# Pre-norm scaling of layer 1 moved from psum eviction to the input rows, and the order of two steps in the RWKV turn

## The edit

`hT` is now written once, by VectorE (`input_rows`), as `xT` times the norm's weight times `inv2`, quarter by quarter behind the residual; ScalarE's pass over the rows and VectorE's later multiplication by `inv2` go. The statistics of the new rows are computed ahead of the residual. The low-rank results and the memory queries are evicted by ScalarE as plain copies (the queries with a constant scale). The thresholds of `h_out` follow. In the turn, `diagonals()` moves ahead of the last two steps of the preparation, the product with `i64` and the reduction that signals `prepared`.

```diff
--- before.py
+++ after.py
@@ -498,7 +498,7 @@
                 pair(j, "vrkv", vunit[:, j, :], f"v1_full{j}")
             sp.wait_ge(sem("p_done"), M_LORA + 2)
             unit(I["wqm1"], 1, 0)
-            sp.wait_ge(sem("h_out"), 16)
+            sp.wait_ge(sem("h_out"), 12)
             for j in range(2):
                 pair(j, "s0", s0[:, j, :], f"s0_full{j}")
             sp.wait_ge(sem("p_done"), M_QM1 + 4)
@@ -979,8 +979,6 @@
                         pe.wait_ge(sem(f"r_full{b}"), 16 * ((o + 2) // 2 + 1))
                     if n % 4 == 0:
                         pe.wait_ge(sem("p_free"), m + 1)
-                    if o == -2 and t == 0:
-                        pe.wait_ge(sem("h_out"), 12 + n + 1)
                     for k in range(4 * (n % 4), 4 * (n % 4) + 4):
                         last = mm(psum[:, m % 2, 0:T], w[:, k, t * P:(t + 1) * P], hT[:, k, :],
                                   start=(k == 0), stop=(k == KT - 1))
@@ -1438,19 +1436,18 @@
                 output_tile(0, M_WO0 + n, n)
             act.wait_ge(sem("n_ms"), 3)
             ac(rsx, inv2, ACT.Sqrt).then_inc(sem("n_rt"), 1)
-
-            for c in range(4):
-                act.wait_ge(sem("x_new"), c + 1)
-                for k in range(4 * c, 4 * c + 4):
-                    last = ac(hT[:, k, :], xT[:, k, :], ACT.Copy, scale=gpre(1)[:, k:k + 1])
-                last.then_inc(sem("h_out"), 1)
             act.wait_ge(sem("n_ms"), 4)
             ac(inv2, inv2, ACT.Sqrt).then_inc(sem("n_rt"), 1)
             act.wait_ge(sem("stored_kv"), 32 * FH // 2)
             act.wait_ge(sem("stored_mem"), 64)
+            act.wait_ge(sem("lr_free"), 1)
+            for t in range(2):
+                tile_out(None, 2, M_LORA + t, pb[0:LORA, t, 1:T + 1], T, width=LORA)
             act.wait_ge(sem("lr_s"), 1)
             ac(wlT[0:LORA, 0, :], sx[0:LORA, 0, :], ACT.Tanh)
             ac(wlT[0:LORA, 1, :], sx[0:LORA, 1, :], ACT.Copy).then_inc(sem("lr_out"), 1)
+            for t in range(4):
+                tile_out(None, 4, M_QM1 + t, qT1[:, t, :], T, scale=SCALE)
 
             def turn_of(o):
                 fill, prepare, solve, late = (0 <= n < RP for n in (o + 2, o + 1, o, o - 1))
@@ -1630,6 +1627,12 @@
                 for k in range(KT):
                     last = stt(dst[:, k, 0:n], src[:, k, 0:n], g[:, k:k + 1], buf[:, 0:n], ALU.mult, ALU.mult)
                 last.then_inc(sem("n_out"), 1)
+
+            def input_rows(c, g, buf):
+
+                for k in range(4 * c, 4 * c + 4):
+                    last = stt(hT[:, k, :], xT[:, k, :], g[:, k:k + 1], buf, ALU.mult, ALU.mult)
+                last.then_inc(sem("h_out"), 1)
 
             def largest_score(o, causal, nm_):
                 dve.wait_ge(sem("at_s"), o + 1)
@@ -1957,14 +1960,19 @@
             ch.do(tt(prx, inv2, B[:, 0:T], ALU.mult))
             ch.do(tt(prx, prx, Xp[:, 0:T], ALU.add))
             dve.wait_ge(sem("n_rt"), 3)
-            for c in range(4):
-                residual(c, rsx).then_inc(sem("x_new"), 1)
             ch.do(tt(accx, rsx, Wp[:, 0:T], ALU.mult))
             ch.do(stt(prx, accx, 2.0, prx, ALU.mult, ALU.add))
             ch.do(ts(prx, prx, 0.0, 1.0 / D, ALU.max, ALU.mult))
             ch.do(ts(inv2, prx, RMS_EPS, None, ALU.add))
             v_.reciprocal(inv2, inv2).then_inc(sem("n_ms"), 1)
+            for c in range(4):
+                ch.do(residual(c, rsx))
+                if c == 0:
+                    dve.wait_ge(sem("n_rt"), 4)
+                input_rows(c, gpre(1), inv2)
+
             ch.do(v_.memset(pb[:, :, 0:1], 0.0))
+            dve.sem_inc(sem("lr_free"), 1)
 
             def shift(x, rows_, p_, prev, mu, dst):
 
@@ -1975,22 +1983,11 @@
                 ch.do(stt(sx[0:rows_, x, :], df[0:rows_, :], mu, cur, ALU.mult, ALU.add))
                 return v_.tensor_copy(dst, p_[:, NPR:T + 1])
 
-
-            dve.wait_ge(sem("n_rt"), 4)
-            for t in range(2):
-                dve.wait_ge(sem("p_done"), M_LORA + t + 1)
-                tt(pb[0:LORA, t, 1:T + 1], psum[0:LORA, (M_LORA + t) % 2, 0:T], inv2[0:LORA], ALU.mult).then_inc(sem("p_free"), 1)
             dve.wait_ge(sem("p_free"), M_LORA + 2 + 2)
             v_.memset(shout[:, SHT - 2:SHT, :], 0.0)
             for x in range(2):
                 last = shift(x, LORA, pb[:, x, :], shL[0:LORA, x, :], muL[0:LORA, x:x + 1], shout[0:LORA, SHT - 2 + x, :])
             last.then_inc(sem("lr_s"), 1)
-            for t in range(4):
-                dve.wait_ge(sem("p_done"), M_QM1 + t + 1)
-                stt(qT1[:, t, :], psum[:, (M_QM1 + t) % 2, 0:T], SCALE, inv2, ALU.mult, ALU.mult).then_inc(sem("p_free"), 1)
-            for c in range(4):
-                rows4 = hT[:, 4 * c:4 * c + 4, :]
-                tt(rows4, rows4, inv2.unsqueeze(1).to_broadcast([P, 4, T]), ALU.mult).then_inc(sem("h_out"), 1)
             dve.wait_ge(sem("lr_out"), 1)
             dve.wait_ge(sem("p_free"), M_QM1 + 4 + 2)
             for h in range(MH):
@@ -2153,10 +2150,10 @@
                     dve.wait_ge(sem("ss_out"), o + 2)
                     tt(zt, s3, bs(r), ALU.mult).then_inc(sem("z_in"), 1)
                     blocks()
+                    diagonals()
                     dve.wait_ge(sem("z_y"), 2 * (o + 1) + 2)
                     ch.do(tt(x3(Z[:, 1, :]), x3(B), i64, ALU.mult))
                     v_.tensor_reduce(ys[:, a, :], x3(Z[:, 1, :]), AX.X, ALU.add).then_inc(sem("prepared"), 1)
-                    diagonals()
                 else:
                     scaled_state()
                 if solve:
```

## What the kernel has to compute

```python
def rmsnorm(x, g):
    y = xf * lax.rsqrt(jnp.mean(xf * xf, axis=-1, keepdims=True) + RMS_EPS)
    return y * g

def rwkv_layer(x, ...):
    h = rmsnorm(x, g_pre)
    p_shift, q_mem, gate = jnp.split(h @ w_in, RWKV_SPLITS, axis=-1)   # r, k, v, decay lora, iclr lora
    prev = jnp.concatenate([shift_prev, p_shift[:, :-1]], axis=1)
    s = p_shift + (prev - p_shift) * mu
    r, k, v, wl, al = jnp.split(s, SHIFT_SPLITS, axis=-1)
    w = -softplus(-(w0 + tanh(wl) @ w_w2)) - 0.5
    a = sigmoid(a0 + al @ w_a2)
    ...                                 # kk = normalised k * k_k, k_mod from k, a
    y, wkv = wkv_recurrence(r_h, decay, k_mod, v_h, kk, a, wkv0)
    ...                                 # group norm of y, plus bonus
    o_mem = memory_attend(q_mem, mem_k, mem_v)
    out = gated_output(o_tok, o_mem, gate, w_o)
    return x + rmsnorm(out, g_post), (wkv, p_shift[:, -1:])
```

## Baseline

| | |
|---|---|
| median of 3 runs | 1845.59 us (1843.46 to 1850.45) |
| profiled execution | 1850.45 us, span 1848.5 us |
| PE busy | 1699.3 us (92%) |
| DVE busy | 964.1 us (52%) |
| ACT busy | 382.6 us (21%) |
| mean granted TensorE clock | 0.962 |
| layer 1 starts with the low-rank projection | at 983.3 us |
| RWKV turns | about 1060 to 1600 us, some 46 us each |
| residual of one quarter on DVE (L1879, L1880) | 1.25 + 1.26 us |
| reciprocal of the second statistic (L1966) | 1.80 us |
| PE waits for DVE's L2166, the copy before the group norm, 1100 to 1660 us | 10.1 us |

### Its profile

One profiled execution on the slowest core, in us unless ns is written; L12 is line 12 of the kernel. 1 busy time (PEld: TensorE's weight loads), 2 busy tenths in 40 slices (PEclk: granted clock), 3 DMA queues, 4 the chain that ended last, 5 costly groups with the idle time before them and its releaser, 6 DMA issues.

```text
span 1848.5 us, 25965 instructions
## 1 busy us (share of the span) xinstructions
PE 1699.3 (92%) x8786; PEld 1290.5 (70%) x8786; DVE 964.1 (52%) x4836; ACT 382.6 (21%) x964; POOL 161.5 (9%) x295
## 2 busy tenths in 40 slices
PE   8998978898889889997998989999999998999996
PEld 6867745566656656665886867777777776678885
DVE  4336647656564655422334367777777776431103
ACT  2010112111121212121102233333333333221011
POOL 0001111222112222211000000000000000020000
PEclk9999989998989999998999999999999999999998
DMA  9239999999999999976435142222222214364331
GB/s 367 98 125 400 376 422 361 416 415 418 420 355 412 418 416 416 365 268 224 155 126 234 36 153 95 95 95 95 100 96 95 95 27 153 103 244 171 137 137 47
DMA packets 103636, 424.30 MB, mean 230 GB/s; under 512 B 42028, under 2 KB 48080, under 8 KB 93776
## 3 DMA queue, kind: packets, MB, share of 16 engines
q0 software_dynamic: 41680, 218.91, 29.8%
q1 hardware_dynamic: 53400, 189.64, 27.4%
q10 hardware_dynamic: 8424, 14.10, 2.1%
HBM read 409.74 MB, written 12.87 MB: 229 GB/s over the span
## 4 chain that ended last, share of the span: by engine, by line
PE 58%; DMA 20%; DVE 11%; ACT 3%; issue 3%; SPq 2%; POOLq 1%; POOL 0%; ACTq 0%; DVEq 0%
PE psum L631 13%; PE psum L683 13%; PE psum L620 10%; DMA kvr<-in_cv 8%; DMA kvr<-in_ck 6%; PE psum L985 4%; PE psum L857 3%; SPq L512 2%; PE psum L669 2%; DVE kmT L2088 2%; DVE kvr L1727 1%; DVE kmT L2086 1%; DMA kmT<-solved_t 1%; PE psum L1071 1%; DMA near<-wring 1%
## 5 line engine op out<-in xcount | busy, mean ns | idle before, releaser
L1727 DVE CUSTOM_DVE_ANT_0 kvr<-kvr,arena 128x128 f32<-128x128 f32 x1536 | 334.7, 286 | 161.6 <-DMA kvr<-in_ck 161.4
L631 PE MATMUL psum<-hT,wring 128*128 128x264 f32 x1408 | 347.2, 402 | 0.0
L631 PEld LDWEIGHTS psum<-hT,wring 128*128 128x128 f32 x1408 | 271.1, 197 | 81.6 <-issue 29.8
L985 PE MATMUL psum<-hT,kvr 128*128 128x264 f32 x1152 | 285.4, 395 | 1.8 <-DVE hT L1993 1.8
L985 PEld LDWEIGHTS psum<-hT,kvr 128*128 128x128 f32 x1152 | 215.4, 193 | 44.3 <-issue 8.9
L857 PE MATMUL psum<-kvr,arena 128*32 128x384 f32 x1024 | 116.1, 528 | 44.0 <-DMA kvr<-in_cv 40.9
L683 PE MATMUL psum<-hT,kvr 128*128 128x264 f32 x512 | 124.1, 399 | 4.6 <-DMA kvr<-in_wg 4.6
L1727 DVE DVE_READ_ACCUMULATOR2_ANT arena<- 128x1 f32 x1536 | 125.0, 81 | 0.0
L631 PE MATMUL psum<-gT,wring 128*128 128x256 f32 x512 | 120.5, 392 | 0.0
L620 PE MATMUL psum<-gT,wring 128*128 128x264 f32 x512 | 115.7, 390 | 0.8 <-DVE gT L1947 0.8
L631 PEld LDWEIGHTS psum<-gT,wring 128*128 128x128 f32 x512 | 98.1, 195 | 24.5 <-issue 10.8
(11 more groups left out here) (387 smaller groups left out, 1979.6 us busy)
## 6 DMA issues: line engine op xcount, KB each, us to landing
kvr<-in_ck POOLq DMA_DIRECT2D x128, 768.0 KB, 12.8
kvr<-in_cv POOLq DMA_DIRECT2D x128, 768.0 KB, 13.5
kvr<-in_wrkv SPq DMA_DIRECT2D x12, 3072.0 KB, 13.6
wring<-in_wkv SPq DMA_DIRECT2D x12, 2048.0 KB, 11.9
wring<-in_wm SPq DMA_DIRECT2D x8, 2048.0 KB, 11.8
wring<-in_wg SPq DMA_DIRECT2D x8, 2048.0 KB, 11.8
wring<-in_wo SPq DMA_DIRECT2D x8, 2048.0 KB, 8.1
kvr<-in_wg SPq DMA_DIRECT2D x8, 2048.0 KB, 9.5
```

The lines of the kernel that those rows point to most:

```text
L631: last = mm(psum[:, m % 2, 0:n], w[:, k, t * P:(t + 1) * P], rhs[:, k, 0:n], start=(k == 0), stop=(k == KT - 1))
L985: last = mm(psum[:, m % 2, 0:T], w[:, k, t * P:(t + 1) * P], hT[:, k, :], start=(k == 0), stop=(k == KT - 1))
L1727: last = v_.tensor_tensor_reduce(page, page, qb[:, n % 2, h * P:(h + 1) * P], 1.0, 0.0, ALU.mult, ALU.add, S[:, n % 2, j * FH + h:j * FH + ...
```

## A guess before measuring

TensorE, nearly saturated inside a turn, was taken to wait for VectorE and a DMA at turn boundaries. Terms 2.8 + 17.6 + 2 + 7 = 29 us, shaded a little: 1873 us, range 1858 to 1888.

## Timing with the edit

Change in run time: +1.4%.

The changed kernel takes 1873.7 us (median of 4 runs, 1868.6 to 1874.6), the kernel before 1847.6 us in the same comparison: ratio 1.0137, 95% interval 1.0108 to 1.0166. It is slower by 26 us.

What follows compares the result with a forecast made beforehand.

Steps and rivals of the forecast that it cites:

- The start of layer 1: First low-rank projection behind layer 0: 4.6 us lost to late rows, 1.78 us regained, net +2.8 us.
- rows scaled late: Start of layer 1: low-rank projection waits for fully scaled rows; first matmul 983.3 to 986.8, end 999.1 to 1003.7, +4.6 us.
- a wait that goes: Start of layer 1: the 1.78 us that TensorE waited for the late scaling disappears.
- the quarter: Start of layer 1: each quarter of rows costs VectorE about 4.4 us, residual 2.5 plus four scalings of 0.43, against 3.6 of matmuls.
- The turns: Boundaries between RWKV turns: 17.6 us over 11 turns, 2 us for the first turn, 7 us from a lower clock.
- shaded off: Whole sum of 29 us: reduced a little, as turns where TensorE arrives late absorb part, giving 1873 us.
- 1.6 us a turn: Turn boundary: 1.4 us more on VectorE and a later low-rank pair (0.9 us), taken as 1.6 us, 17.6 over 11 turns.
- 2 us for the first: First turn: 2 us more, as two projection parts also slide behind.
- 7 us of clock: Turn boundaries: granted clock falls behind a longer wait, 1.3 us each in about half of the turns, 7 us more.
- VectorE's 3.17 us wait: Turn boundary, kernel before: product and 0.69 us reduction ran inside VectorE's 3.17 us wait for the solved blocks.
- The strongest case against: Turn boundaries: TensorE arrives so late that the new order costs nothing; only 1.8 us gained, 1844 us; within 0.5% 0.07, faster 0.03.

## Looking back

### Why the prediction was right, and which of its terms were off

**The main cause.** The change lets VectorE run a product (0.68 us) and a reduction (0.69 us) after the step `diagonals` of each RWKV turn instead of before it. Before it they were free: VectorE still waits some 3.2 us behind them for the solved blocks to come back by DMA, and 4.5 us without them. After it they lie on the loop of the turn: the group norm's first matmul starts 3.7 us or more behind the start of `diagonals` instead of 1.76 us, the low-rank pair is released later too, and TensorE waits 34.0 us at the heads of eleven turns instead of 12.7. With this reordering alone the kernel took 1871.5 us against 1845.8; with the rest of the change alone, the scaling of the input rows, it took 1845.6. The whole change took 1873.7 against 1847.6 us, and 1873 had been forecast.

**The start of layer 1: right in its mechanism, too dear.** The forecast was +4.6 us for rows scaled late and -1.8 us for a wait that goes, +2.8 us net. In the profiles it was +3.4 and -1.9, about +1.5 us, and no difference in the times (ratio 1.0001, interval 0.9983 to 1.0019, which does not exclude the 2.8 us either). The mis-sized term is the quarter: VectorE delivered one in 4.2 us (1.26 + 1.26 + 1.71 us, starts overlapping a little), not 4.4, and the first matmul came 3.2 us later, not 3.5. As a quarter's matmuls take only 3.6 us at full clock, the arrival of the last quarter set the end.

**The turns: right in sum, not in its parts.** 26.6 us had been forecast between the first and the last of the turn boundaries (of the whole, about 2 us were then shaded off), and 26.2 us were found. The forecast had 19.6 us of waiting (1.6 us a turn and 2 us for the first) and 7 us of clock, from half of the turns. Measured over the eleven periods and the same 2563 matmul instructions, TensorE was idle 16.2 us longer (37.2 against 21.0 us) and busy 10.0 us longer (481.4 against 471.4 us). At the boundaries themselves the waiting was sized nearly right: 34.0 against 12.7 us, 21.3 us more. What the forecast had not seen is that other waits would shrink, 3.3 us of it the wait for the gate weights at the end of the turns (4.6 to 1.3 us). The clock was taken 3 us too small. The errors cancelled, and that the sum came out within 1 us is luck. One reading was loose: the product and the reduction had not run inside VectorE's 3.17 us wait but just ahead of it; the conclusion, that they were free there, stands.

**Why the clock cost more than was forecast.** The forecast let the clock fall in half of the turns, at 1.3 us a fall. It fell in nine of the ten turn heads from turn 1 on, where TensorE had waited 2.0 to 3.5 us, and at the first head behind a wait of 7.0 us. Among turns 1 to 9 one head stayed at full clock, and it gives the price. In busy time by stretch, for 7.5 us of the head of a turn where the clock fell and of the one where it did not (columns PE, PEld, DVE, ACT, POOL, then granted clock, DMA share, GB/s):

```profile
1186.20:1193.70 7.50, 6.31 (x21) 5.16 (x22) 7.10 (x22) 3.42 (x4) 0.00 (x0) 0.77 0.76 271
1373.26:1380.76 7.50, 6.31 (x29) 5.38 (x30) 7.10 (x22) 4.12 (x6) 0.00 (x0) 1.00 0.78 283
```

The busy time is the same, 6.31 us, but 21 matmul instructions were done in it instead of 29. From the low-rank pair to the second group norm matmul the full-clock head took 5.86 us, seven others 7.55 and one 9.03: 1.7 us a fall, and 3.2 us once. In the kernel before, the head of a turn lost its clock in three of eleven, one of them behind the 4.6 us wait for the gate weights. With idle matmuls in the wait, at a clock of 0.99, the periods took 503.4 instead of 514.2 us and the kernel 1865.7 instead of 1873.7. The Trainium skill, on the page "TensorE: Matmul & The Clock Gate", section "What's actually happening", says that a clock gate lets TensorE run at 1.2 or at 2.4 GHz, by how busy it has been recently. By that, the 0.77 above is a mean over a stretch in both states. The trace agrees: cut into stretches of 5 us, the periods have none below 0.50; the stretch behind the 7.0 us wait (below) has just that, and behind another head two successive stretches have 0.68 and then 1.00.

```profile
1095.00:1100.00 5.00, 5.00 (x12) 3.82 (x13) 4.12 (x13) 2.14 (x3) 0.00 (x0) 0.50 0.91 316
```

**Where the waiting comes from.** The forecast named two things at the boundary: VectorE 1.4 us later, and the low-rank pair, formerly done inside TensorE's wait, released later. Each was tried by itself on the kernel before. VectorE's 1.4 us alone (two idle products behind `diagonals`, the signal on time) took 1863.9 us against 1844.5; the late signal alone (product and reduction in their old place) took 1852.8 against 1844.5. So VectorE's delay is the larger, as in the forecast, where it made 1.4 of the 1.6 us a turn. Both carry their own clock falls, and the late signal came 1.3 us earlier than in the changed kernel, so that they cannot be added to the microsecond. The signal that came late also releases loads of SyncE for a later pair; no cost of this shows, as TensorE's only wait for a load in the turns, that for the gate weights, was shorter than before.

**The strongest case against.** It was that TensorE reaches every boundary so late that the new order is free. It does not: in the kernel before it already waited at nearly all boundaries, 0.2 to 2.1 us, and so had nothing to hide a delay of 1.4 us behind. The 92% PE busy of the page was no protection: a nearly full engine that still waits at the same place in each turn is bound by the loop through that place.

**What stays open.** Whether TensorE would be fully covered if it had other work at the boundary was not settled. With two projection parts put ahead of the pair the kernel took 1867.3 us; the wait had moved behind the pair, to ScalarE's sigmoids and their 1.28 us table load.

### What to carry to other kernels

In a loop that passes through a DMA wait, ask of each instruction whether it stands before or behind the wait: ahead of it 1.4 us were free, behind it the same 1.4 us, with the signal that hangs on them, cost about 25 us over eleven turns, although VectorE is only 52% busy. And when TensorE's wait in a loop grows, split the loss into idle time and busy time: if the busy time of the same matmuls grows and the granted clock is lower, each fall has a price of its own on top of the wait. Check by the number of instructions that both stretches hold the same matmuls: here a cut at the step that had moved in relation to TensorE's work made 10 us of clock look like 13.

### What the runs showed of the hardware that was not expected

Waits of about 2 us were enough for the clock to fall: in the changed kernel it fell behind waits of 2.03, 2.04 and 2.06 us, and stayed up behind one of 2.30 us. So near this length the duration of the wait alone does not tell whether the clock falls. And matmuls that do nothing useful (four, about 1.8 us, in each turn) made the changed kernel 8 us faster by its medians, since they ran in time that was idle anyway and kept the clock up.
